# Power tables stored in whole rows, modulation chunks 12 to 14 later, two square buffers in the GLU, and the output projection's first loads earlier and its transposes later

### What is the reference?

```python
mod = (jax.nn.silu(c) @ w_mod[l] + b_mod[l])[:, None, :]
sh1, sc1, gt1, sh2, sc2, gt2 = jnp.split(mod, N_MOD, axis=-1)
h = rmsnorm(x, g_mix[l]) * (1.0 + sc1) + sh1
proj = h @ w_in[l]
u, q, k, v = jnp.split(proj, [SSM_WIDTH, SSM_WIDTH + ATTN_WIDTH, SSM_WIDTH + 2 * ATTN_WIDTH], axis=-1)
# s5_mixer: y is a diagonal state-space scan of u (64 groups of 16 channels, 64 states), plus d_skip * u
vg = jax.nn.gelu(y)
y_ssm = vg * jax.nn.sigmoid(vg @ w_glu + b_glu)
# dilated_attention: 8 heads of 128 with rotary positions, three dilated windows joined by their lse
y_att = dilated_attention(q, k, v, positions)
y = jnp.concatenate([rmsnorm(y_ssm, g_ssm_out[l]), rmsnorm(y_att, g_attn_out[l])], axis=-1)
x = x + gt1 * (y @ w_out[l])
h = rmsnorm(x, g_ffn[l]) * (1.0 + sc2) + sh2
f = (jax.nn.silu(h @ w_gate[l]) * (h @ w_up[l])) @ w_down[l]
x = x + gt2 * f
return rmsnorm(x, g_final)
```

### Which lines change?

The tables' DRAM tensor becomes [128, 2, 2112], so that each partition's row is stored in one piece, and the 16 later loads of a slice pick their columns from it. The load of g_att moves behind the x tiles. Chunk 12 of the modulation is loaded behind the barrier into stage m in place of ahead of it, the product of chunk 13 is made in round 1 in place of 0, and chunk 14 is loaded from round 1. In the GLU the squares go to two buffers in turn, and the scaled output is written by VectorE in place of ScalarE. The projection's loads of gt1, sh2, G2, g_ffn and the first x tile are issued by stage g; for that, g_ffn goes to hb2's space and the x tile to wkqs'. The transposes of tile tt come after the second column block of tile tt + 2 in place of after the last of tile tt + 1.

```diff
...
         tmul = [yspare[:, 3840 + 544 * i:4384 + 544 * i].bitcast(F32) for i in range(3)]
-        tabd = nc.dram_tensor("tabd", [16, 128, 264], F32).ap()
+        tabd = nc.dram_tensor("tabd", [128, 2, 2112], F32).ap()
         cgd = nc.dram_tensor("cgd", [8, 128, 8 * 528], BF16).ap()
...
             sp.dma_start(out=selt[:], in_=sel[:, :]).then_inc(a_in, 16)
-            sp.dma_start(out=gatb, in_=g_att[0:1, :].partition_broadcast(128)).then_inc(a_in, 16)
             sp.dma_start(out=gm, in_=g_mix[0:1, :].partition_broadcast(128)).then_inc(a_in, 16)
...
             for k, t in ((0, yk), (1, yi)):
-                sp.dma_start(out=tabd.rearrange("h p x -> p h x")[:, :, 132 * k:132 * k + 132], in_=t.rearrange("p (h x) -> p h x", h=16)).then_inc(t_w, 16)
+                sp.dma_start(out=tabd[:, k, :], in_=t).then_inc(t_w, 16)
             sp.wait_ge(h_modmm, 7)
...
             sp.wait_ge(h_hb, 16)
+            sp.dma_start(out=gatb, in_=g_att[0:1, :].partition_broadcast(128)).then_inc(a_in, 16)
 
...
                     sp.wait_ge(t_add, 8 * (h - 1))
-                sp.dma_start(out=tslice[h % 2][:, 0:264], in_=tabd[h]).then_inc(t_sl[h % 2], 16)
+                sp.dma_start(out=tslice[h % 2][:, 0:264].rearrange("p (k x) -> p k x", k=2), in_=tabd[:, :, 132 * h:132 * h + 132]).then_inc(t_sl[h % 2], 16)
                 sp.dma_start(out=tslice[h % 2][:, 264:520], in_=sbl[h]).then_inc(t_sl[h % 2], 16)
...
                     pool.dma_start(out=wv[:], in_=wiv[:, :, 3584:4096]).then_inc(a_wv, 16)
-                elif s in MOD_STEP:
+                elif s in MOD_STEP and s < 63:
                     mod_load(pool, MOD_STEP[s] + 1)
...
                     pool.wait_ge(a_Of, u + 1)
+                    if u == 0:
+                        pool.wait_ge(a_in, 48)
                     if h2 >= 2:
...
             selneg = col[:, 16:17]
-            dve.wait_ge(a_in, 48)
+            dve.wait_ge(a_in, 32)
             go(dve.tensor_scalar(out=selneg, in0=selt[:, 1:2], scalar1=-1.0, scalar2=-NEG, op0=ALU.add, op1=ALU.mult))
...
 
-        MOD_ROUND = {0: 13, 2: 14, 4: 15}
+        MOD_ROUND = {1: 13, 2: 14, 4: 15}
 
...
                     mod_store(sp, MOD_ROUND[ct])
-                    if ct == 0:
+                    if ct == 1:
                         mod_bias(sp, 15)
...
         def m_gps(pool):
+            mod_load(pool, 12)
             pool.dma_start(out=Bst[:].rearrange("p (h g) c -> p h (g c)", h=16), in_=sbl.rearrange("h p x -> p h x")[:, :, 128:192]).then_inc(m_bst, 16)
...
                     next_load(ct + 4)
-                if ct in (0, 2):
-                    mod_load(pool, 14 + ct // 2)
+                if ct in (1, 2):
+                    mod_load(pool, 13 + ct)
                 if ct == 4:
...
 
-        ysel = hview[:, 16384:18432].bitcast(F32)
+        ysel = [hview[:, 16384:18432].bitcast(F32), mrow[:].rearrange("p a b -> p (a b)")]
         osm = [hview[:, 18432 + 2048 * i:20480 + 2048 * i].bitcast(F32) for i in range(2)]
...
             sp.dma_start(out=vgT[:, 7, :], in_=vgd[7].rearrange("g c s x -> (g c) (s x)")).then_inc(t_st[0], 16)
+            for dst, row in ((gt1, 0), (sh2, 1), (G2, 2)):
+                sp.dma_start(out=dst[:], in_=modd[0:1, 2048 * row:2048 * row + 2048].partition_broadcast(128)).then_inc(o_mod, 16)
+            sp.dma_start(out=gf, in_=g_ffn[0:1, :].partition_broadcast(128)).then_inc(o_mod, 16)
+            res_in(sp, 0)
 
...
                 if jt == 0:
-                    pool.tensor_copy(out=sqssm, in_=ysel).then_inc(s_sqsum, 1)
+                    pool.tensor_copy(out=sqssm, in_=ysel[0]).then_inc(s_sqsum, 1)
                 else:
                     pool.wait_ge(s_sqsum, jt)
-                    pool.tensor_tensor(out=sqssm, in0=sqssm, in1=ysel, op=ALU.add).then_inc(s_sqsum, 1)
+                    pool.tensor_tensor(out=sqssm, in0=sqssm, in1=ysel[jt % 2], op=ALU.add).then_inc(s_sqsum, 1)
 
...
                 act.wait_ge(s_osm, 4 * jt + 4)
-                if jt > 0:
-                    act.wait_ge(s_sqsum, jt)
-                act.activation(out=ysel, in_=osm[jt % 2], func=AF.Square).then_inc(s_sq, 1)
-                act.activation(out=yT[:, jt, :], in_=osm[jt % 2], func=AF.Identity, scale=gsl[:, jt:jt + 1]).then_inc(s_yT, 1)
+                if jt >= 2:
+                    act.wait_ge(s_sqsum, jt - 1)
+                act.activation(out=ysel[jt % 2], in_=osm[jt % 2], func=AF.Square).then_inc(s_sq, 1)
             for jt in range(8):
...
                                           in1=gte[hc].rearrange("p (r h n m) -> p h r n m", r=4, h=2, n=2)[:, h], op=ALU.mult).then_inc(s_osm, 1)
+                dve.wait_ge(s_osm, 4 * jt + 4)
+                dve.tensor_scalar(out=yT[:, jt, :], in0=osm[jt % 2], scalar1=gsl[:, jt:jt + 1], scalar2=None, op0=ALU.mult).then_inc(s_yT, 1)
 
...
             gt1, sh2, G2 = (sb(n, [128, D], F32, ph) for n in ("gt1", "sh2", "G2"))
-            hb2 = [sb("hb2_%d" % i, [128, D], BF16, ph) for i in range(2)]
+            hb2all = sb("hb2", [128, 2 * D], BF16, ph)
+            hb2 = [hb2all[:, 0:D], hb2all[:, D:2 * D]]
             onesf = sb("onesf", [128, 1], F32, ph)
...
 
-        xt2 = [xflat[:, 0:2048], xflat[:, 2048:4096], wbigf[:, 0:2048]]
-        hf2 = gf = wbigf[:, 2048:4096]
+        xt2 = [wkqs[:, 0:4096].bitcast(F32), xflat[:, 0:2048], wbigf[:, 0:2048]]
+        hf2, gf = wbigf[:, 2048:4096], hb2all[:].bitcast(F32)
         tA = [spare[:, 1024:1536], mrow[:, 0, :]]
...
 
+        def res_in(sp, tt):
+            for q in range(4):
+                sp.dma_start(out=xt2[tt % 3][32 * q:32 * q + 32, :], in_=rows_of_tile(xb[1024:2048, :], tt, q)).then_inc(o_x[tt % 3], 16)
+
         def o_sp(sp):
-            for dst, row in ((gt1, 0), (sh2, 1), (G2, 2)):
-                sp.dma_start(out=dst[:], in_=modd[0:1, 2048 * row:2048 * row + 2048].partition_broadcast(128)).then_inc(o_mod, 16)
-            sp.dma_start(out=gf, in_=g_ffn[0:1, :].partition_broadcast(128)).then_inc(o_mod, 16)
-
-            def x_in(tt):
-                for q in range(4):
-                    sp.dma_start(out=xt2[tt % 3][32 * q:32 * q + 32, :], in_=rows_of_tile(xb[1024:2048, :], tt, q)).then_inc(o_x[tt % 3], 16)
-            for tt in range(3):
-                x_in(tt)
+            for tt in range(1, 3):
+                res_in(sp, tt)
             for tt in range(8):
...
                     sp.wait_ge(n_hf, tt + 1)
-                    x_in(tt + 3)
+                    res_in(sp, tt + 3)
 
...
                 act.wait_ge(o_add, 4 * tt + 4)
+                if tt == 0:
+                    act.wait_ge(n_g2, 1)
                 if tt >= 2:
...
 
-                act.activation(out=hb2[tt % 2][:], in_=xt2[tt % 3], func=AF.Square, accum_out=ss2[:, tt:tt + 1]).then_inc(n_sq, 1)
+                act.activation(out=hb2[tt % 2], in_=xt2[tt % 3], func=AF.Square, accum_out=ss2[:, tt:tt + 1]).then_inc(n_sq, 1)
 
...
                 dve.wait_ge(n_hf, tt + 1)
-                dve.tensor_tensor(out=hb2[tt % 2][:], in0=hf2, in1=sh2[:], op=ALU.add).then_inc(n_hb, 1)
+                dve.tensor_tensor(out=hb2[tt % 2], in0=hf2, in1=sh2[:], op=ALU.add).then_inc(n_hb, 1)
             for tt in range(8):
...
                     mm.then_inc(done, 1)
-                if dc == 3 and tt > 0:
-                    h_turn(tt - 1)
+                if dc == 1 and tt > 1:
+                    h_turn(tt - 2)
+            h_turn(6)
             h_turn(7)
...
```

### What does the profiler show before the change?

The page is one execution under the profiler, slowest core; times in us unless marked ns, Lnnn a source line. Parts: engine busy times, 40 slices in busy tenths (PEclk is TensorE's granted clock), DMA queues, the critical chain, the costliest instruction groups (busy, mean ns, idle before and its releaser), DMA issues.

```text
span 2143.9 us, 28810 instructions; the slowest of 8 cores (2107.7 to 2143.9 us)
## 1 busy us (share of the span) xinstructions
PE 1804.7 (84%) x10149; PEld 870.6 (41%) x10320; DVE 846.7 (39%) x1544; ACT 594.6 (28%) x995; POOL 356.9 (17%) x399
## 2 busy tenths in 40 slices
PE   2425889998989877873788699999999999999997
PEld 0103444554455533431334344444444444444443
DVE  7717837777885424642266411101110111022034
ACT  1106734554265632541533200000000000011012
POOL 1000032222133222230343300000000000101100
PEclk8657987889999988996799899999999999999999
DMA  9995398883486869978774397555555554734646
GB/s 192 174 167 176 99 130 126 127 128 66 99 128 95 107 145 166 170 147 160 180 179 118 86 144 97 75 72 74 74 78 79 79 79 89 167 85 58 98 64 158
DMA packets 268190, 253.79 MB, mean 118 GB/s; under 512 B 78064, under 2 KB 244464, under 8 KB 260368
## 3 DMA queue, kind: packets, MB, share of 16 engines
q0 software_dynamic: 211280, 154.42, 52.1%
q1 hardware_dynamic: 56768, 97.52, 16.0%
HBM read 358.09 MB, written 33.91 MB: 183 GB/s over the span
## 4 chain that ended last, share of the span: by engine, by line
PE 64%; DMA 10%; DVE 9%; issue 5%; SPq 5%; ACT 3%; POOL 1%; POOLq 1%; DVEq 0%; ACTq 0%
PE ps L1841 28%; PE ps L1845 14%; PE ps L842 5%; PE ps L1309 4%; DMA wbig<-w_mod 3%; PE ps L1665 3%; PE ps L174 2%; DMA yT<-xb 2%; SPq L345 2%; DVE yT L696 2%; SPq L357 1%; PE ps L832 1%; DMA vgd<-vgsh 1%; PE ps L881 1%; DVE Pt L775 1%
## 5 line engine op out<-in xcount | busy, mean ns | idle before, releaser
L1841 PE MATMUL ps<-yT,hT 128*128 128x512 bf16 x2759 | 607.4, 380 | 4.8 <-ACTq L141 1.8
L1841 PEld LDWEIGHTS ps<-yT,hT 128*128 128x128 bf16 x2816 | 276.1, 98 | 335.8 <-issue 5.3
L1780 DVE TENSOR_TENSOR actT<-ps,sg 128x512 bf16<-128x512 f32 x88 | 60.9, 692 | 554.3 <-PE ps L1841 554.3
L1845 PE MATMUL ps<-yT,actT 128*128 128x512 bf16 x974 | 215.9, 379 | 0.9
L1759 ACT ACTIVATE sg<-ps 128x512 f32<-128x512 f32 x88 | 52.5, 597 | 547.7 <-PE ps L1841 547.7
L842 PE MATMUL ps<-hT,wkqs 128*128 128x512 bf16 x752 | 186.8, 404 | 4.3 <-DVE mrow L182 1.9
L1845 PEld LDWEIGHTS ps<-yT,actT 128*128 128x128 bf16 x992 | 97.1, 98 | 117.0
L1309 PE MATMUL ps<-hT,wkqs 128*128 128x512 bf16 x496 | 114.2, 389 | 12.4 <-POOLq L141 10.6
L433 POOL TENSOR_TENSOR spare<-spare,sinT 128x512 f32<-128x512 f32 x48 | 61.0, 1271 | 375.7 <-ACT spare L504 375.7
L832 PE MATMUL ps<-wbig,hT 128*128 128x512 bf16 x499 | 115.5, 389 | 3.1 <-ACT V L488 2.1
L916 PE MATMUL ps<-hT 128*128 128x512 bf16 x126 | 47.5, 555 | 83.3 <-DMA hT<-w_mod 82.9
(11 more groups left out here) (309 smaller groups left out, 2364.8 us busy)
## 6 DMA issues: line engine op xcount, KB each, us to landing
wbig<-w_mod POOLq DMA_DIRECT2D x16, 2048.0 KB, 20.7
hT<-w_gate POOLq DMA_DIRECT2D x22, 1024.0 KB, 9.5
hT<-w_up POOLq DMA_DIRECT2D x22, 1024.0 KB, 13.9
hT<-w_mod POOLq DMA_DIRECT2D x8, 2048.0 KB, 33.9
yT<-w_down POOLq DMA_DIRECT2D x31, 512.0 KB, 7.2
wkqs<-w_in POOLq DMA_DIRECT2D x24, 512.0 KB, 13.4
cgd<-yT SPq DMA_DIRECT2D x64, 132.0 KB, 3.5
ctab<-cgd SPq DMA_DIRECT2D x8, 1056.0 KB, 10.3
```

The source lines that it names most:

```text
L1780: dve.tensor_tensor(out=actT[:, f, hc * 512:(hc + 1) * 512], in0=ps[4 + n % 4], in1=sg[n % 2][:], op=ALU.mult).then_inc(f_act, 1)
L1841: mm = pe.matmul(ps[bank], lhsT=wt[:, kt, f2 * 128:(f2 + 1) * 128], rhs=h2T[:, kt, tsl], start=(kt == 0), stop=(kt == KT - 1))
L1845: return pe.matmul(ps[tt], lhsT=actT[:, 4 * fb + fi, tt * 128:(tt + 1) * 128], rhs=wdslot(11 * dc + fb)[:, fi, :], start=(fb == 0 and fi = ...
```

### What were the times without the change?

| what | value |
|---|---|
| time, median of 3 runs | 2136.06 us (2132.28 to 2377.17) |
| the profiled execution's own time | 2145.46 us |
| span of the profiled core (slowest of 8) | 2143.9 us |
| spans of the 8 cores | 2107.7 to 2143.9 us |
| TensorE matmul busy | 1804.7 us, 84% |
| VectorE (DVE) busy | 846.7 us, 39% |
| ScalarE (ACT) busy | 594.6 us, 28% |
| GpSimd (POOL) busy | 356.9 us, 17% |
| DMA before 163 us | engines full, 170 to 187 GB/s |
| VectorE busy in the projection, 1111 to 1128 us | 11.24 of 17 us |
| stage f | from about 1217 us to the end |

### Did it help?

Run time went down by 1.4%.

| what | before | after |
|---|---|---|
| time, median of the first runs | 2136.06 us | 2102.59 us |
| ratio after / before, 95% interval | | 0.9864 (0.9818 to 0.991) |
| the profiled execution's own time | 2145.46 us | 2102.87 us |
| mean span of the 8 cores in it | 2125.9 us | 2089.3 us |

The change makes the kernel 1.4% faster, some 29 us, where 55 us were forecast. The interval of the ratio allows 19 to 39 us, and the two medians differ by 33.5 us. The profiled execution of before was 9 us above its median, so the profiles show a little more than the ratio does: 36.6 us on the mean of the cores.

What follows compares the result with a forecast made beforehand. The kernel was taken as a chain of five stages joined by barriers, whose waits cross all four changed places. Savings of 20 + 13 + 8 + 17 = 58 us gave 2078, raised to 2081 us for loads pulled together; range 2052 to 2110.

Steps and rivals of the forecast that it cites:

- four savings of 20, 13, 8 and 17 us: Savings forecast ahead of the first x tile, in the state-space stage, in the GLU and in the output projection, in that order.
- faster by over 2%: The outcome for the whole kernel's time that the prediction gave a chance of 0.70.
- the price in the state-space stage: State-space stage: B's load queues behind chunk 12 and chunk 14 has one round less of slack; of 22 us, 13 taken.
- The power tables: Ahead of the first x tile: whole rows cut 39.89 us of issuing; x still waits for modulation, so about half, 20 us.
- The state-space barrier: State-space stage's start: the barrier waits 10.6 us for GpSimd's queue to finish issuing chunk 12, and this goes.
- B behind chunk 12: State-space stage: the small B load now queues behind chunk 12, a cost within the cut from 22 us to 13.
- Chunk 13's wait: State-space stage: TensorE's longest wait for w_mod, 11.4 us, goes; against it chunk 14 has one round less of slack.
- The GLU's two buffers: GLU: square and sum, 1.07 and 2.37 us, no longer in series; GpSimd alone sets the pace, saving 8 us.
- The projection: Output projection: seven of eight transpose waits go, 17 us, and mostly the 3.2 us on first drains; 17 us taken.

### Why was the prediction wrong?

The forecast was 55 us, from four savings of 20, 13, 8 and 17 us; 29 us came by the ratio and 36.6 on the mean of the cores in the profiles. The direction was right, and faster by over 2% was not. The main cause of the gain is that the power tables are stored in whole rows: with the tables in 528-byte pieces again and all else changed, the first transposes of x started 29 us later and the kernel took 2134.1 us, with 2097.0 to 2106.3 us for three other variants on that chip. The second cause is the later transposes of the output projection: with them alone put back the kernel took 2123.8 us, against 2104.5 and 2105.8 us for two other variants on its chip. The main cause of the shortfall is the state-space stage, which gave back 5.3 us where a gain of 13 was forecast, and after it the GLU, which gave back 4.4 where a gain of 8 was forecast. The term that failed most is the price in the state-space stage: 9 us were set aside for B's load behind chunk 12 and for chunk 14's shorter slack, and these cost 13.5 and 10.7 us. The tables and the projection brought 5 us more each than forecast, for reasons that were in no term of the sum.

- **The power tables (20 us forecast; 30.0 gained at the first tile, 25.3 at the attention's end).** The step said that the x load must still wait for the seventh modulation product, and took half of the 39.89 us of issuing for that reason. The wait is real: x was issued at 119.40 us in place of 121.95, so only 2.6 of the 30 us came from the issue. The cost of the pieces lay in the landing. The x tile stood behind them in the DMA queues, and ScalarE could start on it at 130.0 us, 10.6 us after its issue, where its landing had taken 40.6, while the second table landed after 24.4 us in place of 77.9. The term was too small by 10 us at its place, 5 us at the attention's end; what took the rest between the two was not tried.
- **The state-space barrier (10.6 us of the 22; 6.8 gained).** The step said that the barrier waits for GpSimd's queue to finish issuing chunk 12. It waits for the chunk's landing. On core 2 of the kernel before, it was issued at 743.88 us, landed 17.3 us later, at 761.2, and the first matmul started at 762.1:

```profile
743.88 1.20 POOL L168 DMA_DIRECT2D wbig<-w_mod  x1 [3.90 <-PE ps L174]
DMA to landing us min/median/max: 17.3/17.3/17.3
```

  On all eight cores the first matmul followed that landing by 0.5 to 0.9 us. From the attention's last transposes to the stage's first matmul it took 15.2 us with chunk 12 alone back ahead of the barrier, and 8.3 without it.
- **B behind chunk 12 (named, and priced with a part of 9 us; cost 13.5).** This term failed by its size. The 256 KB load of B took 31.7 us to land in place of 6.2, since GpSimd's queue had chunk 12 in front of it, and the way from the stage's first matmul to its product with B went from 18.1 to 31.6 us. With B issued first and all else changed it took 20.5 us, so the order in the queue was the cause. The barrier's gain was more than lost.
- **Chunk 13's wait (11.4 us, said to go, with a part of the 9 us for chunk 14; nothing gained).** This step failed. The wait did go from chunk 13, but chunk 14, now loaded after chunk 13's product in round 1 and used in round 2, was waited for: 10.7 us on the mean of the cores, where the wait at chunk 13 had been 9.4. With the old rounds put back it stood at chunk 13 again, 8.0 us, and the stretch from the first product with B to the GLU took 206.8 us, within the 203.5 to 208.7 of the kernels with the new rounds. One buffer serves the chunks. On core 2 chunk 14 took 28.1 us to land (837.76 to 865.81), and a round took 20.5 where nothing was waited for (787.58 to 808.03), so a chunk that is loaded in one round and used in the next was exposed in both placements.
- **The GLU's two buffers (8 us forecast; 1.0 us lost up to the last sum).** This step failed. It took the square on ScalarE and the sum on GpSimd, which did hold the stage before, as the only serial pair, and GpSimd as the next pace. ScalarE, however, was already busy for 25.24 of 29.8 us, and the change gave its scaling to VectorE, whose operations took longer while GpSimd was adding; VectorE then was busy for 29.17 of 31.0 us. In the changed kernel the scaling takes 2.65 us when it falls on a sum and 0.75 when not, and four products 3.56 against 1.43:

```profile
1015.51 0.75 DVE L1469 TENSOR_SCALAR yT<-hT,gsl 128x1024 bf16<-128x1024 f32 x1
1016.18 1.43 DVE L1465 TENSOR_TENSOR hT<-hT 128x256 f32<-128x256 bf16 x4
1017.71 2.65 DVE L1469 TENSOR_SCALAR yT<-hT,gsl 128x1024 bf16<-128x1024 f32 x1
1020.28 3.56 DVE L1465 TENSOR_TENSOR hT<-hT 128x256 f32<-128x256 bf16 x4
```

  GpSimd's sums in the same stretch:

```profile
1017.33 2.47 POOL L1433 TENSOR_TENSOR spare<-spare,hT 128x1024 f32<-128x1024 f32 x1 [3.22 <-ACT hT L1440]
1019.95 2.60 POOL L1433 TENSOR_TENSOR spare<-spare,mrow 128x1024 f32<-128x1024 f32 x1
```

  The long scaling, from 1017.71 to 1020.36, starts inside one sum and ends after it (1019.80); the short one, from 1015.51, lies where GpSimd is idle; and the long products, from 1020.28 to 1023.84, start inside the next sum and end after it (1022.55). A pair of turns took 8.45 us (1011.83 to 1020.28), 4.2 us each, where one took 3.7 before. The Trainium skill, SBUF — State Buffer, section Who interferes with whom, says that VectorE and GpSimd share a pair of ports, that a VectorE operation with two inputs in SBUF contends with a GpSimd operation that reads SBUF, and that one in a two-port mode and a GpSimd operation exclude each other, so that the later one blocks fully; the stretched operations agree with it. With the scaling back on ScalarE and the two buffers kept, the way from the first sigmoid to the last sum took 29.9 us, no better than the 29.8 of before. GpSimd's sum was off the chain of waits there; TensorE's GLU matmuls, whose last stretch took 20.9 us before, 20.4 after and 21.1 in this variant on core 2, and VectorE's stretched products (19.60 us for the 32 that had taken 14.54) stood on it. So GpSimd was not the next pace; how the stage would run without the stretching was not tried.
- **The GLU's barrier (not foreseen; 2.1 of the 4.4 us, on the mean of the cores).** It opens 0.4 to 0.8 us after the later of the last sum and the landing of the last projection weights. With 5 MB of constant loads and x issued beside them the two loads of the weights took 36.2 us on average to land on core 2, in place of 19.7, and were the later event on six of eight cores. The Trainium skill, DMA: Bandwidth & Descriptors, section Issuing engines are not separate DMA queues, says that the DMAs of all engines interleave on the same 16 DMA engines; the 36.2 us agree with it. With the loads moved back to the projection the weights landed 13 to 21 us ahead of the last sum, and the barrier came 2.1 us earlier after it. With the 1.0 us up to the last sum, and 1.1 us ahead of the first sigmoid that nothing here explains, this is nearly all that the GLU gave back.
- **The projection (17 us forecast; 22.1 gained).** Right in its mechanism and close in its size. On core 2 the waits at the transposes fell by 14.4 us (26.9 to 12.5, two left in place of one) and the 3.2 us on the first drains went, 17.6 us together. The rest was in no term of the sum: TensorE was busy in the projection for 121.2 us in place of 125.6 on the mean of the cores, at mean granted clocks of 0.93 to 0.94 in place of 0.92 to 0.93 and with the same number of matmul records to within one on each core. The later transposes gave 16.8 us and the earlier loads 3.4, by the kernels that undid each. With the old transposes alone put back, the four cores with a mean clock of 0.94 took 149.7 to 150.8 us and the four with 0.92 took 153.4 to 154.1, so the clock goes with some 3 us there; why it was higher was not tried.

The feed-forward part took 926.6 us before and 927.7 after, so nothing was given back there.

### What carries over to other kernels?

A store in many small pieces is to be priced by the landing of what stands behind it in the queues, not by its issue alone, and a small load that the next step needs goes ahead of a large one on the same queue. Before an operation is moved to an engine, look at who is busy in that stretch and whether a neighbour slows it. A second buffer takes away one wait, and what it is worth depends on what holds the stage next, TensorE's own matmuls included. A wait that is shifted between rounds is gone only if the buffer's next load finds a round free, and loads that the issuing engine must drain at a barrier belong to the barrier's price.

### What did the runs show of the hardware that was not expected?

- The drain of GpSimd at a barrier lasted until the transfers that it had issued had landed: at the state-space barrier of the kernel before, the first matmul started 0.5 to 0.9 us after the landing on each of the eight cores (14.1 to 18.4 us after the issue), and at the GLU's barrier 0.4 to 0.5 us after the landing on each core where that was the later event.
- 4096 pieces of 528 bytes, 2.1 MB in all, kept SyncE's queue for about 40 us and took up to 77.9 us to land, with the engines full of other traffic; in rows of 8448 bytes it was 0.8 us and 24.4 us. The x tile issued next landed after 40.6 us in the one case, and was in use 10.6 us after its issue in the other.
- A load of 256 KB took 31.7 us to land behind one of 2 MB in GpSimd's queue, and 7.4 us ahead of it.
- A scaling of VectorE (128x1024 f32 to bf16) took 0.75 us by itself and 2.65 us across a sum of GpSimd.
